# Hybrid decoder layer on eight cores: the second half of the V projection is computed one head at a time, between the units of the QK projection

## The chip, the cores and the metric

The kernel runs on one Trainium2 chip, on 8 cores. Each core takes one batch element (`BATCH` = 8) and runs the same program; no core waits for another. The metric is the device time in microseconds of the slowest core, as the median of the runs.

## The reference, cut to what matters

One layer: RMS norm, one combined input projection, two groups of heads, one output projection. Group A is a gated linear recurrence and is not touched. Group B is differential attention with 8 heads. The change concerns how `zv`, the V projection, gets its turn:

```python
h = rms_norm(x, norm_gain[l])                 # (8, 4096, 1024)
z = jnp.einsum("bsd,de->bse", h, w_in[l])
zq = z[..., OFF_Q:OFF_K].reshape(bsz, s, ATT_HEADS, 2, HEAD_DIM)
zk = z[..., OFF_K:OFF_V].reshape(bsz, s, ATT_HEADS, 2, HEAD_DIM)
zv = z[..., OFF_V:OFF_ATT_G].reshape(bsz, s, ATT_HEADS, V_DIM)   # 8 heads of 128
g_att = z[..., OFF_ATT_G:D_IN]
q = rms_norm(zq, q_norm_gain[l])              # per head component of 64
k = rms_norm(zk, k_norm_gain[l])
att = diff_attention(q, k, zv, rel_bias, lam) # (softmax1 - lam softmax2) v, causal
att = rms_norm(att, subln_gain[l]) * (1.0 - lam_init)
y_att = att.reshape(bsz, s, ATT_WIDTH) * jax.nn.silu(g_att)
mix = jnp.concatenate([y_lru, y_att], axis=-1)
x = x + jnp.einsum("bse,ed->bsd", mix, w_out[l])
```

## The kernel before

The program is a list of operations, each with the tiles that it reads and writes. A small scheduler (`Sched`) keeps one queue per engine in the order in which the Python code calls `op`, and puts a semaphore wait in front of an operation for each other engine or DMA on whose last writer or reader it depends. So the order on each engine is the order of the code, and a matmul group that is to overwrite a PSUM bank waits there until the last reader of the bank is done; what stands behind it on TensorE waits too.

The stages in order of time:

- Input (0 to 116 us): `x` is loaded, normalised and transposed into `xT`, 8 tiles of 128 channels by 4096 tokens in bf16, kept in SBUF to the end of the attention.
- Group A (116 to 609 us): 32 units of the recurrence; their results go to the scratch tensor `mixscr` in DRAM.
- Group B (609 to 2382 us): a loop over the 8 heads `h`, below.
- Output projection (2382 us to the end): `mixscr` and `w_out` are read back and multiplied (L726).

One head of group B has two phases. The first is the projection phase. It has 16 units, 8 blocks of 512 tokens for Q and 8 for K. A unit is split in two calls. `ip1` does 8 matmuls of 128x512 (helper `proj_fm`, L309; the weights are those of the head, `wh`, which alternate between two buffers) into a PSUM bank, and squares the result on ScalarE (L522). `ip2`, called after the next unit's `ip1`, sums the squares over the head's channels with one matmul (L529) into another bank; ScalarE takes Ln (L531) and Exp (L533) of it, and VectorE multiplies the first bank by that (L536) and writes Q or K. Only this last step sets the unit's first bank free. Banks come from `nbank(NB_IP)`, which hands out the banks 0 to 6 in turn (`NB_IP` = 7; bank 7 belongs to the transposes of `tail3`). Then 8 gate units follow (L309 again, Tanh on ScalarE, L558 on VectorE).

The second phase is the attention: 144 steps over blocks of keys. A step is the two score matmuls (L585, L587; near the diagonal also the bias matmuls L591, L593), Exp on ScalarE (L598), and up to 8 matmuls of 128x129 with the probabilities as weights and `Vc` as the moving operand (L613), which add up in the banks 4, 5 and 6. At the end of each block of queries `tail1` copies these banks out (L624) and works on the copies (L626 to L636); `tail2` (ScalarE L642, L644, VectorE L647) and `tail3` (TensorE transposes L658, VectorE L663, one store) are called some steps later. For the last block of a head they are carried over into the next head's projection phase: the list `carry` is emptied one entry at a time after the units 3 and 4.

`Vc` holds V for four heads at a time: 32 token blocks by 4 slots by 130 columns, of which the last two are ones. It is filled by `vgroup`, called 32 times at the start of head 0 (heads 0 to 3) and 32 times at the start of head 4 (heads 4 to 7), ahead of the QK units. A `vgroup` is 8 matmuls with 128 tokens of `xT` as weights and 512 columns of `wv` as the moving operand (L506), and one VectorE copy of the bank into the four slots (L509). The second 512 columns of `wv` are loaded at head 1 (`load_wv(1)`, L184, on the POOL queue behind `load_wh`).

Of the kernel before, what the change touches and what calls it, by code (L numbers as in the profile page):

```python
# [18 lines left out]
OFF_LX, OFF_LG, OFF_Q, OFF_K, OFF_V, OFF_AG = 0, 1024, 2048, 3072, 4096, 5120  # L19
# [11 lines left out]
class Sched:  # L31
# [9 lines left out]
    def op(self, eng, fn, reads=(), writes=(), dma=None, ndma=1):  # L41
        o = _Op()
        o.eng = eng
        o.fn = fn
        o.signal = False
        o.value = 0
        o.ndma = ndma
        o.dom = ("dma", dma) if dma is not None else eng
        deps = dict(self.bar)

        def add(d):
            if d is None:
                return
            k = d.dom
            if k not in deps or deps[k].idx < d.idx:
                deps[k] = d

        for r in reads:
            add(self.lastw.get(r))
        for r in writes:  # L60
            add(self.lastw.get(r))
            for d in self.lastr.get(r, {}).values():
                add(d)
        lst = self.domops.setdefault(o.dom, [])
        o.idx = len(lst)
        lst.append(o)
        for r in writes:
            self.lastw[r] = o
            self.lastr[r] = {}
        for r in reads:  # L70
            self.lastr.setdefault(r, {})[o.dom] = o
        o.deps = list(deps.values())
        self.q[eng].append(o)
        return o
# [42 lines left out]
def build(stop=None, dbg=False):  # L117
# [6 lines left out]
    win_d = dram("w_in", [D, DIN], F32, "ExternalInput")  # L124
# [31 lines left out]
    ps = nc.alloc_psum_tensor("ps", [128, 8, 512], F32)  # L156

    xT = sb([128, 8, S], BF16)
# [15 lines left out]
    wv = sb([128, 8, 512], BF16, at_top)  # L174
# [8 lines left out]
    def load_wv(g):  # L183
        op("pool", lambda e, g=g: [e.dma_start(out=wv[:], in_=win_d[:, OFF_V + g * 512:OFF_V + (g + 1) * 512].rearrange("(k p) n -> p k n", p=128))],  # L184
           writes=["wv"], dma="wv")
# [5 lines left out]
    op = sch.op  # L191

    def col(t, c):
# [24 lines left out]
       reads=["rbaug", "e1s"], writes=[("ps", 0)])  # L218
# [3 lines left out]
       reads=["vrow_d"], writes=["hk8"], dma="hk8")  # L222
    for h in range(8):
        b = h % 4
        op("pe", lambda e, h=h, b=b: e.matmul(ps[:, b, 0:256], jmat, hk8[:, h, :], start=True, stop=True),
           reads=["hk8", "cst"], writes=[("ps", b)])
        op("dve", lambda e, h=h, b=b: e.tensor_copy(out=biasT[:, h, :], in_=ps[:, b, 0:256]),
           reads=[("ps", b)], writes=["biasT"])
# [6 lines left out]
       reads=["lamv"], writes=["lprod"])  # L235
    op("dve", lambda e: e.tensor_tensor(out=lprod[:, 64:128], in0=lamv[:, 128:192], in1=lamv[:, 192:256], op=ALU.mult),
       reads=["lamv"], writes=["lprod"])
# [3 lines left out]
       reads=["sm_ls"], writes=["sm_le"])  # L241
    op("dve", lambda e: e.tensor_tensor(out=col(small, SM_LS + 4), in0=col(small, SM_LS + 2), in1=col(small, SM_LS + 3),
                                        op=ALU.subtract), reads=["sm_le"], writes=["sm_l"])
# [3 lines left out]
       reads=["cvec"], writes=["sm_t0"])  # L247
    op("act", lambda e: e.activation(out=small[:, SM_T0 + 8:SM_T0 + 16], in_=small[:, SM_T0:SM_T0 + 8], func=AF.Ln, bias=1.0),
       reads=["sm_t0"], writes=["sm_t1"])
# [15 lines left out]
    for tg in range(8):  # L265
# [3 lines left out]
            out=buf[:], in_=x_d[tg * 512:(tg + 1) * 512, :].rearrange("(j p) d -> p j d", p=128))],  # L269
           writes=bk, dma="xa%d" % (tg % 3))  # L270
        for j in range(4):
            tb = tg * 4 + j
            op("act", lambda e, buf=buf, j=j, tb=tb: e.activation(out=sqj[:], in_=buf[:, j, :], func=AF.Square,
                                                                  accum_out=col(small, SM_SS + tb)),
               reads=[bk[j]], writes=["sqj", ("ss", tg)])
# [4 lines left out]
        for j in range(4):  # L280
            tb = tg * 4 + j
            if j < 3:
                op("act", lambda e, buf=buf, j=j, tb=tb: e.activation(out=buf[:, j, :], in_=buf[:, j, :], func=AF.Copy,
                                                                      scale=col(small, SM_RSTD + tb)),
                   reads=[bk[j], ("rstd", tg)], writes=[bk[j]])
            else:
                op("dve", lambda e, buf=buf, j=j, tb=tb: e.tensor_scalar(out=buf[:, j, :], in0=buf[:, j, :], scalar1=col(small, SM_RSTD + tb),
                                                                         scalar2=1.0, op0=ALU.mult, op1=ALU.mult),
                   reads=[bk[j], ("rstd", tg)], writes=[bk[j]])
        for c in range(8):  # L290
            def tr(e, buf=buf, c=c):
# [7 lines left out]
               reads=[("ps", c), "cvec"], writes=[("xT", c, tg)])  # L299
# [15 lines left out]
    def nbank(n=8, lo=0):  # L315
        b = lo + bankc[0] % n
        bankc[0] += 1
        return b
# [135 lines left out]
    Vc = sb([128, 32, 4, 130], BF16, at)  # L454
# [5 lines left out]
    NB_IP = 7  # L460
    zsq = [sb([128, 512], BF16, at) for _ in range(NZ)]
    rq = [sb([128, 512], F32, at) for _ in range(NZ)]
    NPT = 4
    pt = [sb([128, 2, 512], BF16, at) for _ in range(NPT)]
# [17 lines left out]
        op("pool", lambda e: [e.dma_start(out=wo_q[wq][:], in_=wout_d[512 * wq:512 * (wq + 1), :].rearrange("(k p) n -> p k n", p=128))],  # L482
           writes=[("wo", wq)] + wo_res[wq], dma="wo%d" % wq)

    op("dve", lambda e: e.memset(Vc[:, :, :, 128:130], 1.0), writes=["Vc"])

    zi = [0]
    carry = []
# [1 line left out]
    for h in range(8):  # L490
# [1 line left out]
            load_wh(h + 1)  # L492
        w = wh[h % 2]
        wres = ("wh", h % 2)
        vgroups = []
        if h == 1:
            load_wv(1)
        if h % 4 == 0:

            def vgroup(tb):  # L500
                bk_ = nbank(NB_IP)

                def fv(e):
                    r = None
                    for k in range(8):
                        r = e.matmul(ps[:, bk_, :], xT[:, k, tb * 128:(tb + 1) * 128], wv[:, k, :], start=(k == 0), stop=(k == 7))  # L506
                    return r
                op("pe", fv, reads=["wv"] + [("xT", k, tb // 4) for k in range(8)], writes=[("ps", bk_)])
                op("dve", lambda e: e.tensor_copy(out=Vc[:, tb, :, 0:128], in_=ps[:, bk_, :].rearrange("p (a b) -> p a b", a=4)),  # L509
                   reads=[("ps", bk_)], writes=["Vc"])  # L510
            for tb_ in range(32):
                vgroup(tb_)
        units = [(which, tc) for which in (0, 1) for tc in range(8)]
        st = {}

# [24 lines left out]
        for ui in range(len(units) + 1):  # L540
            if ui < len(units):
                ip1(*units[ui])
            if ui >= 1:
                ip2(*units[ui - 1])
            if ui >= 3 and carry:
                carry.pop(0)()
        while carry:
            carry.pop(0)()
        while vgroups:
            vgroup(vgroups.pop(0))  # L550
        for tc in range(8):
            i2 = zi[0] % NZ
            zi[0] += 1
# [3 lines left out]
               reads=[("ps", b1)], writes=[("rq", i2)])  # L557
            op("dve", lambda e, tc=tc, i2=i2, b1=b1: e.scalar_tensor_tensor(out=sgT[:, tc * 512:(tc + 1) * 512], in0=rq[i2][:], scalar=1.0,  # L558
                                                                           in1=ps[:, b1, :], op0=ALU.add, op1=ALU.mult),
               reads=[("ps", b1), ("rq", i2)], writes=[("sg", tc)])  # L560
# [3 lines left out]
        hv = h % 4  # L564
# [36 lines left out]
        def s_pv(i, hv=hv):  # L601
            qc, kb = steps[i]
            j0 = max(0, kb - 4 * qc)
            p_ = pt[i % NPT]

            def fpv(e):
                r = None
                for j in range(j0, 4):
                    for comp in range(2):
                        a = j * 2 + comp  # L610
                        bank = 4 + a // 3
                        o0 = (a % 3) * 129
                        r = e.matmul(ps[:, bank, o0:o0 + 129], p_[:, comp, j * 128:(j + 1) * 128], Vc[:, kb, hv, 0:129],  # L613
                                     start=(kb == 0 and a % 3 == 0), stop=(kb == 4 * qc + j), skip_group_check=True)
                return r
            op("pe", fpv, reads=[("pt", i % NPT), "Vc"], writes=[("ps", 4), ("ps", 5), ("ps", 6)])

        def tail1(qc, ts_):
            accs, rden, ot, ssq = accs2[ts_], rden2[ts_], ot2[ts_], ssq2_[ts_]
# [55 lines left out]
        i = 0  # L675
# [32 lines left out]
    for tc in range(8):  # L708
# [3 lines left out]
           reads=[("mixd", i) for i in range(16)], writes=[mres], dma="mixc%d" % (tc % 2))  # L712
        for j in range(4):
            tb = tc * 4 + j
# [3 lines left out]
               writes=[("xres", tb % 2)], dma="xres%d" % (tb % 2))  # L718
            for half in range(2):
                bk_ = nbank()  # L720

                for wq in range(4):
# [8 lines left out]
                    out=orr[:, half * 512:(half + 1) * 512], in0=ps[:, bk_, :], in1=xr[:, half * 512:(half + 1) * 512], op=ALU.add),  # L731
                   reads=[("ps", bk_), ("xres", tb % 2)], writes=[("ores", tb % 2)])
            st = op("act", lambda e, orr=orr, tb=tb: [e.dma_start(out=out_d[tb * 128:(tb + 1) * 128, :], in_=orr[:])],
                    reads=[("ores", tb % 2)], writes=[("outd", tb)], dma="ores%d" % (tb % 2))
# [110 lines left out]
```

How the kernel before makes its waits and increments, by code:

```python
    def emit(self, name, eng, sems):  # L99
        waited = {}
        for o in self.q[name]:
            for d in o.deps:
                if self._skip(o, d):
                    continue
                if waited.get(d.dom, 0) >= d.value:
                    continue
                eng.wait_ge(sems[d.dom], d.value)
                waited[d.dom] = d.value
            r = o.fn(eng)
            if isinstance(o.dom, tuple):
                for i in r:
                    i.then_inc(sems[o.dom], 16)
            elif o.signal:
                r.then_inc(sems[o.dom], 1)
```

## Time and profile before

| what | value |
|---|---|
| time, median of 2 runs | 2648.93 us (2641.51 to 2656.34) |
| time of the profiled execution | 2638.62 us |
| its span on the slowest core (core 7) | 2637.1 us, so 1.5 us lie around it |
| spans of the 8 cores | 2610.3 to 2637.1 us |
| mean granted TensorE clock, cores | 0.953 to 0.962 |
| TensorE busy | 2241.2 us (85%) |
| ScalarE busy | 1752.1 us (66%) |
| VectorE busy | 1133.4 us (43%) |
| chain that ended last, TensorE's share | 59% |

Times are microseconds, means of one instruction are nanoseconds. "PE" is TensorE's matmuls, "PEld" its weight loads, which run beside them; "DVE" is VectorE, "ACT" ScalarE. A matmul's duration runs from its first column in to its last result out, so matmuls that follow each other overlap, and the pitch of a group comes from the distance of the starts. A row of the timeline may merge several instructions of a line: its time is then from the first start to the last end. What stands in brackets is the idle time of the engine just before, and what ended it.

### The profile page before, as it was taken

The page shows a single profiled execution, that of the slowest core. Times are in us where ns is not written, and L with a number is a line of the kernel's source. Part 1 is how long each engine was busy: PE and PEld are TensorE (multiplying, and loading weights), DVE is VectorE, ACT ScalarE, POOL GpSimd, SP SyncE. Part 2 cuts the span into 40 slices and gives each one's busy share as a digit, 9 for nine tenths or more (in the row PEclk, how much of TensorE's full clock was granted, in tenths as well). Part 3 has the DMA queues.
Part 4 walks back from the last instruction along what each step waited for, and adds up shares of the span by engine and source line. Part 5 has one row for each costly group of instructions (what it writes and reads, how often), then busy time and mean ns, then how long its engine had stood idle before and what let it go on. Part 6 is the DMA issues. An engine that isn't in the chain of part 4 may idle for free.

```text
span 2637.1 us, 47819 instructions; the slowest of 8 cores (2610.3 to 2637.1 us)
## 1 busy us (share of the span) xinstructions
PE 2241.2 (85%) x17138; PEld 1252.7 (48%) x17138; DVE 1133.4 (43%) x2556; ACT 1752.1 (66%) x2268; POOL 41.3 (2%) x52
## 2 busy tenths in 40 slices
PE   3577777767989989989989998998899889986999
PEld 3433233323456455456555545555555554552444
DVE  4568787884342343342343334234325324321111
ACT  4577787771688778778868547886887887880000
POOL 0000000000000000000000000000000000000000
PEclk7699998998999999999999999999999999997999
DMA  5511111301100000010010001001000003005665
GB/s 181 120 21 26 27 29 25 56 17 21 19 19 7 11 14 8 3 21 6 5 19 8 3 3 20 7 5 18 9 5 5 7 5 53 9 7 161 207 224 191
DMA packets 91668, 105.68 MB, mean 40 GB/s; under 512 B 44803, under 2 KB 72748, under 8 KB 91436
## 3 DMA queue, kind: packets, MB, share of 16 engines
q1 hardware_dynamic: 40748, 68.53, 8.1%
q0 software_dynamic: 46080, 17.30, 6.2%
q10 hardware_dynamic: 4608, 16.78, 1.6%
q8 instruction: 142, 2.33, 0.4%
q14 instruction: 90, 0.74, 0.1%
HBM read 86.34 MB, written 33.57 MB: 45 GB/s over the span
## 4 chain that ended last, share of the span: by engine, by line
PE 59%; DVE 19%; ACT 10%; issue 7%; DMA 4%; DVEq 1%; ACTq 0%; SPq 0%; POOL 0%
PE ps L613 15%; PE ps L309 14%; PE ps L585 9%; PE ps L726 7%; PE ps L506 4%; PE ps L591 3%; DVE t L624 3%; ACT t L598 3%; DMA t<-mixscr 3%; DVE t L632 2%; PE ps L593 2%; DVE t L392 2%; DVE t L636 2%; PE ps L388 1%; DVE t L630 1%
## 5 line engine op out<-in xcount | busy, mean ns | idle before, releaser
L598 ACT ACTIVATE t<-ps 128x1024 bf16<-128x1024 f32 (+3 forms) x1152 | 1025.0, 966 | 162.8 <-PE ps L593 95.0
L613 PE MATMUL ps<-t,t 128*128 128x129 bf16 x8448 | 677.1, 224 | 15.4 <-DVE t L624 14.5
L309 PE MATMUL ps<-t,t 128*128 128x512 bf16 x2560 | 606.3, 392 | 20.3 <-DMA t<-w_in 15.3
L613 PEld LDWEIGHTS ps<-t,t 128*128 128x128 bf16 x8448 | 514.2, 99 | 195.6 <-issue 190.6
L585 PE MATMUL ps<-t,t 64*128 64x512 bf16 (+3 forms) x1152 | 422.4, 367 | 111.4 <-ACT t L598 104.7
L587 PE MATMUL ps<-t,t 64*128 64x512 bf16 (+3 forms) x1152 | 429.1, 373 | 0.0
L309 PEld LDWEIGHTS ps<-t,t 128*128 128x128 bf16 x2560 | 257.1, 101 | 342.9 <-issue 64.4
L624 DVE COPY t<-ps 128x387 f32<-128x387 f32 (+1 forms) x192 | 99.0, 516 | 614.6 <-PE ps L613 601.0
L726 PE MATMUL ps<-woq,t 128*128 128x512 bf16 x1024 | 227.3, 385 | 24.1 <-DMA t<-mixscr 24.1
L585 PEld LDWEIGHTS ps<-t,t 64*128 64x128 bf16 x1152 | 106.8, 93 | 254.1 <-issue 153.8
L522 ACT ACTIVATE t<-ps 128x512 bf16<-128x512 f32 x128 | 76.3, 596 | 187.3 <-PE ps L309 174.1
L726 PEld LDWEIGHTS ps<-woq,t 128*128 128x128 bf16 x1024 | 101.1, 99 | 150.2 <-issue 33.8
L536 DVE SCALAR_TENSOR_TENSOR t<-ps,t,t 128x512 bf16<-128x512 f32 x128 | 95.7, 750 | 149.7 <-PE ps L309 102.3
L591 PE MATMUL ps<-t,t 128*128 128x256 bf16 (+1 forms) x624 | 138.2, 259 | 0.0
L593 PE MATMUL ps<-t,t 128*128 128x256 bf16 (+1 forms) x624 | 135.2, 254 | 0.0
L730 DVE TENSOR_TENSOR t<-ps,t 128x512 f32<-128x512 f32 x64 | 44.3, 692 | 207.1 <-PE ps L726 207.1
L506 PE MATMUL ps<-t,t 128*128 128x512 bf16 x512 | 112.2, 382 | 19.2 <-DMA mixscr<-t 19.2
L587 PEld LDWEIGHTS ps<-t,t 64*128 64x128 bf16 x1152 | 106.8, 93 | 0.0
L647 DVE TENSOR_SCALAR t<-t,t 128x128 f32<-128x128 f32 x256 | 73.3, 286 | 73.7 <-ACT t L644 52.5
L632 DVE SCALAR_TENSOR_TENSOR t<-t,t,t 128x128 f32<-128x128 f32 x256 | 90.0, 352 | 27.8 <-DVE t L630 0.5
L388 PE MATMUL ps<-t,t 128*128 128x512 bf16 x256 | 63.8, 393 | 44.9 <-DVE t L378 22.8
L400 ACT ACT_TABLE_LOAD x32 | 41.1, 1283 | 91.1 <-PE ps L398 91.1
(99 smaller groups left out, 1974.9 us busy)
## 6 DMA issues: line engine op xcount, KB each, us to landing
t<-x SPq DMA_DIRECT2D x8, 2048.0 KB, 9.0
t<-mixscr SPq DMA_DIRECT2D x8, 2048.0 KB, 12.4
t<-x SPq DMA_DIRECT2D x32, 512.0 KB, 5.9
out<-t ACTq DMA_DIRECT2D x32, 512.0 KB, 5.6
t<-w_in POOLq DMA_DIRECT2D x40, 256.0 KB, 7.5
mixscr<-t SPq DMA_DIRECT2D x32, 256.0 KB, 2.4
mixscr<-t SPq DMA_DIRECT2D x64, 128.0 KB, 2.1
woq<-w_out POOLq DMA_DIRECT2D x4, 1024.0 KB, 12.7
```

Source lines behind the costliest of these rows:

```text
L309: r = e.matmul(ps[:, bank, :], wt[:, widx, k, :], xT[:, k, tc * 512:(tc + 1) * 512], start=(k == 0), stop=(k == 7))
L506: r = e.matmul(ps[:, bk_, :], xT[:, k, tb * 128:(tb + 1) * 128], wv[:, k, :], start=(k == 0), stop=(k == 7))
L536: op("dve", lambda e: e.scalar_tensor_tensor(out=dst[:, tc * 512:(tc + 1) * 512], in0=ps[:, b1, :], scalar=gsc, in1=rq[i2][:], op0=ALU.mul ...
L585: e.matmul(ps[:, sb_, c0:512], kT[0:64, kb * 128:(kb + 1) * 128], qT[0:64, qc * 512 + c0:(qc + 1) * 512], start=True, stop=not near, skip_ ...
L587: r = e.matmul(ps[:, sb_ + 1, c0:512], kT[64:128, kb * 128:(kb + 1) * 128], qT[64:128, qc * 512 + c0:(qc + 1) * 512], start=True, stop=not ...
L591: e.matmul(ps[:, sb_ + comp, cc0:cc0 + wdt], identb[:], bhi[:, h, bc0:bc0 + wdt], start=False, stop=False, skip_group_check=True)
L593: r = e.matmul(ps[:, sb_ + comp, cc0:cc0 + wdt], identb[:], blo[:, h, bc0:bc0 + wdt], start=False, stop=True, skip_group_check=True)
L598: op("act", lambda e: e.activation(out=p_[:, :, c0:512], in_=ps[:, sb_:sb_ + 2, c0:512], func=AF.Exp), reads=sres, writes=[("pt", i % NPT)])
L613: r = e.matmul(ps[:, bank, o0:o0 + 129], p_[:, comp, j * 128:(j + 1) * 128], Vc[:, kb, hv, 0:129], start=(kb == 0 and a % 3 == 0), stop=(k ...
L624: op("dve", lambda e, bnk=bnk, n=n: e.tensor_copy(out=accs[:, bnk * 387:bnk * 387 + n * 129], in_=ps[:, 4 + bnk, 0:n * 129]), reads=[("ps" ...
L632: op("dve", lambda e, j=j: e.scalar_tensor_tensor(out=ot[:, j, :], in0=av[:, 2 * j + 1, 0:128], scalar=rden[:, 2 * j + 1:2 * j + 2], in1=o ...
L726: r = e.matmul(ps[:, bk_, :], m[:, ei, j * 128:(j + 1) * 128], wo_q[ei // 4][:, ei % 4, half * 512:(half + 1) * 512], start=(ei == 0), sto ...
```

## The change

The 32 calls of `vgroup` at head 4 go. In their place the heads 1 to 4 each compute V for one later head, `h + 3`, into the slot `(h - 1) % 4`, which the head before has just finished reading. Eight pieces (`vpiece`) per head are put behind the units 1, 3, 5, ..., 15 of the QK loop. A piece is 32 matmuls with 128 tokens of `xT` as weights and 128 columns of `wv` as the moving operand: four token blocks side by side in one PSUM bank, taken from the same `nbank(NB_IP)` as the units' banks, and one VectorE copy into the slot. The 128 columns of `wv` for it are loaded at the start of each of these heads, and the dependency on `Vc` is split by slot. Head 0 and the heads 5 to 7 keep their instructions.

```diff
-        vgroups = []
-        if h == 1:
-            load_wv(1)
-        if h % 4 == 0:
-
+        vq = []
+        if h == 0:
             def vgroup(tb):
...
-                   reads=[("ps", bk_)], writes=["Vc"])
+                   reads=[("ps", bk_)], writes=[("Vc", s_) for s_ in range(4)])
             for tb_ in range(32):
                 vgroup(tb_)
+        elif h <= 4:
+            hv_n = h + 3
+            slot = (h - 1) % 4
+            op("pool", lambda e, hv_n=hv_n: [e.dma_start(out=wv[:, :, 0:128],
+                                                         in_=win_d[:, OFF_V + hv_n * 128:OFF_V + (hv_n + 1) * 128].rearrange("(k p) n -> p k n", p=128))],
+               writes=["wv"], dma="wv")
+
+            def vpiece(g, slot=slot):
+                bk_ = nbank(NB_IP)
+
+                def fv(e):
+                    r = None
+                    for t4 in range(4):
+                        tb = 4 * g + t4
+                        for k in range(8):
+                            r = e.matmul(ps[:, bk_, t4 * 128:(t4 + 1) * 128], xT[:, k, tb * 128:(tb + 1) * 128], wv[:, k, 0:128],
+                                         start=(k == 0), stop=(k == 7), skip_group_check=True)
+                    return r
+                op("pe", fv, reads=["wv"] + [("xT", k, g) for k in range(8)], writes=[("ps", bk_)])
+                op("dve", lambda e: e.tensor_copy(out=Vc[:, 4 * g:4 * g + 4, slot, 0:128], in_=ps[:, bk_, :].rearrange("p (a b) -> p a b", a=4)),
+                   reads=[("ps", bk_)], writes=[("Vc", slot)])
+            vq = [lambda g=g: vpiece(g) for g in range(8)]
...
             if ui >= 3 and carry:
                 carry.pop(0)()
+            if ui % 2 == 1 and vq:
+                vq.pop(0)()
         while carry:
             carry.pop(0)()
-        while vgroups:
-            vgroup(vgroups.pop(0))
+        while vq:
+            vq.pop(0)()
...
-            op("pe", fpv, reads=[("pt", i % NPT), "Vc"], writes=[("ps", 4), ("ps", 5), ("ps", 6)])
+            op("pe", fpv, reads=[("pt", i % NPT), ("Vc", hv)], writes=[("ps", 4), ("ps", 5), ("ps", 6)])
```

Two places on TensorE show what moves. The line numbers of the changed kernel are its own: its L548 is L529 of before, its L679 is L658, its L525 is the piece.

The first is TensorE in head 1, from the units 3 and 4 on, in the kernel before. `t_43` is `xT`, `t_106` the weights of head 1, `t_46` the matrix that sums the squares, `t_107` to `t_110` the squares of four units in turn, `t_44` the identity and `t_129` the rows that `tail3` transposes:

```order
L529 MATMUL ps<-t_110,t_46 128x512 [waits dve,act]
L658 MATMUL ps<-t_44,t_129 128x128 [waits dve]
L658 MATMUL ps<-t_44,t_129 128x128 x3
L309 MATMUL ps<-t_43,t_106 128x512 x8
L529 MATMUL ps<-t_107,t_46 128x512 [waits act]
L309 MATMUL ps<-t_43,t_106 128x512 x8
L529 MATMUL ps<-t_108,t_46 128x512 [waits dve,act]
```

The same place in the changed kernel; `t_54` is `wv`:

```order
L525 MATMUL ps<-t_54,t_43 128x128 [waits dve]
L525 MATMUL ps<-t_54,t_43 128x128 x31
L309 MATMUL ps<-t_43,t_106 128x512 x8
L548 MATMUL ps<-t_110,t_46 128x512 [waits act]
L679 MATMUL ps<-t_44,t_129 128x128 [waits dve]
L679 MATMUL ps<-t_44,t_129 128x128 x3
L309 MATMUL ps<-t_43,t_106 128x512 x8
L548 MATMUL ps<-t_107,t_46 128x512 [waits act]
L525 MATMUL ps<-t_54,t_43 128x128 [waits dve]
L525 MATMUL ps<-t_54,t_43 128x128 x31
```

Before, the transposes of `tail3` stood right behind a unit's sum; now a piece and a unit's 8 matmuls stand between the point where `tail2` was queued and these transposes. Every second unit has 32 narrow matmuls behind it, and each piece from the second on has a wait for VectorE in front.

The second place is the start of head 4 in the kernel before, TensorE from the last matmuls of head 3's attention on (`t_53` is head 4's `wh`):

```order
L613 MATMUL ps<-t_102,t_118 128x129 [waits act]
L613 MATMUL ps<-t_102,t_118 128x129
L506 MATMUL ps<-t_54,t_43 128x512 [waits d_wv]
L506 MATMUL ps<-t_54,t_43 128x512 x23
...
L506 MATMUL ps<-t_54,t_43 128x512 [waits dve]
L506 MATMUL ps<-t_54,t_43 128x512 x7
L309 MATMUL ps<-t_43,t_53 128x512 [waits dve,d_wh0]
L309 MATMUL ps<-t_43,t_53 128x512 x7
```

In the changed kernel the rows of L506 are gone from there, and the units of head 4 follow at once, with pieces between them as in the heads 1 to 3.

## Rows read from the trace of the kernel before

**Rows 1.** Page, the chain that ended last: shares of the span, by engine.

```profile
PE 59%; DVE 19%; ACT 10%; issue 7%; DMA 4%; DVEq 1%; ACTq 0%; SPq 0%; POOL 0%
```

**Rows 2.** Groups, 600 to 2381 us: busy us, mean ns, idle before, releasers.

```profile
L585 PE MATMUL ps<-t,t 64*128 64x512 bf16 (+3 forms) x1152 | 422.4, 367 | 111.4 <-ACT t L598 104.7 <-DVE t L558 6.1
```

**Rows 3.** Busy us by stretch: PE, PEld, DVE, ACT, POOL; clock, DMA share, GB/s.

```profile
868.00:916.50 48.50, 45.92 (x214) 20.47 (x212) 23.84 (x49) 33.09 (x58) 0.00 (x0) 1.00 0.01 4
880.00:901.00 21.00, 21.00 (x101) 9.52 (x99) 7.89 (x11) 16.82 (x30) 0.00 (x0) 1.00 0.02 7
1489.50:1544.80 55.30, 55.30 (x259) 25.09 (x258) 26.83 (x52) 0.00 (x0) 0.00 (x0) 1.00 0.00 1
```

**Rows 4.** Timeline, head 1, one unit of the QK projection: start us, us, instruction.

```profile
881.78 0.38 PE L529 MATMUL ps<-t,t 128*128 128x512 bf16 x1
882.00 1.89 PE L309 MATMUL ps<-t,t 128*128 128x512 bf16 x8
882.04 0.60 ACT L522 ACTIVATE t<-ps 128x512 bf16<-128x512 f32 x1 [2.51 <-PE ps L309]
882.54 0.59 ACT L531 ACTIVATE t<-ps 128x512 f32<-128x512 f32 x1
883.22 0.63 ACT L533 ACTIVATE t<-t 128x512 f32<-128x512 f32 x1
883.73 0.38 PE L529 MATMUL ps<-t,t 128*128 128x512 bf16 x1
883.95 0.75 DVE L536 SCALAR_TENSOR_TENSOR t<-ps,t,t 128x512 bf16<-128x512 f32 x1 [2.81 <-ACT t L533]
```

**Rows 5.** Chain that ended last, head 4's V block: start us, us, what.

```profile
1489.70 55.27 PE ps L506 x256
```

**Rows 6.** Groups from 1489.5 to 1544.8 us: VectorE's copy of V.

```profile
L509 DVE CAST t<-ps 128x512 bf16<-128x512 f32 x31 | 21.4, 692 | 26.0 <-PE ps L506 25.2 <-DVE t L509 0.9
```

**Rows 7.** Page, groups: the narrow matmuls of the attention.

```profile
L613 PE MATMUL ps<-t,t 128*128 128x129 bf16 x8448 | 677.1, 224 | 15.4 <-DVE t L624 14.5
```

**Rows 8.** Timeline, attention of head 0, the same narrow matmuls.

```profile
837.42 1.84 PE L613 MATMUL ps<-t,t 128*128 128x129 bf16 x16 [0.25 <-DVE t L624]
...
847.32 0.63 PE L613 MATMUL ps<-t,t 128*128 128x129 bf16 x8
847.88 0.39 PE L585 MATMUL ps<-t,t 64*128 64x512 bf16 x1
```

**Rows 9.** Timeline, starts of the projection phases of heads 1 and 2.

```profile
867.81 3.61 PE L309 MATMUL ps<-t,t 128*128 128x512 bf16 x16
868.07 1.76 DVE L624 COPY t<-ps 128x387 f32<-128x387 f32 x3 [20.53 <-PE ps L613]
...
874.85 1.41 DVE L536 SCALAR_TENSOR_TENSOR t<-ps,t,t 128x512 bf16<-128x512 f32 x2
875.74 1.89 PE L309 MATMUL ps<-t,t 128*128 128x512 bf16 x8 [0.21 <-DVE t L536]
...
1075.19 3.61 PE L309 MATMUL ps<-t,t 128*128 128x512 bf16 x16 [1.59 <-DVE t L624]
```

**Rows 10.** Timeline, TensorE's idle times in the projection phases of heads 1, 2 and 4.

```profile
879.59 0.63 PE L658 MATMUL ps<-t,t 128*128 128x128 f32 x4 [1.75 <-DVE t L647]
902.21 0.38 PE L529 MATMUL ps<-t,t 128*128 128x512 bf16 x1 [0.62 <-ACT t L522]
1087.32 0.63 PE L658 MATMUL ps<-t,t 128*128 128x128 f32 x4 [2.47 <-DVE t L647]
1556.58 0.63 PE L658 MATMUL ps<-t,t 128*128 128x128 f32 x4 [2.12 <-DVE t L647]
1557.05 2.95 PE L309 MATMUL ps<-t,t 128*128 128x512 bf16 x8
1562.40 0.38 PE L529 MATMUL ps<-t,t 128*128 128x512 bf16 x1
```

**Rows 11.** Page, DMA issues of the weights: queue, KB each, us to landing.

```profile
t<-w_in POOLq DMA_DIRECT2D x40, 256.0 KB, 7.5
```

More of the change, by code:

```diff
@@ L483, in load_wo @@
            writes=[("wo", wq)] + wo_res[wq], dma="wo%d" % wq)
-    op("dve", lambda e: e.memset(Vc[:, :, :, 128:130], 1.0), writes=["Vc"])
+    op("dve", lambda e: e.memset(Vc[:, :, :, 128:130], 1.0), writes=[("Vc", s_) for s_ in range(4)])
     zi = [0]
```

## The prediction

> **What bounds the kernel now.** I read the page's chain first: TensorE has 59% of it [rows 1]. But the share is a mean over stages, so I asked for groups in the stretch of group B. In the attention, TensorE's score matmuls wait 104.7 us for the Exp of L598 [rows 2]: that phase is ScalarE's, and TensorE work saved there would buy little. The busy time by stretch shows that the projection phase is of the other kind [rows 3]: in the steady part of head 1 (880 to 901 us) TensorE is busy 21.0 of 21.0 us, ScalarE 16.8, VectorE 7.9. In the whole phase (868 to 916.5) TensorE is busy 45.9 of 48.5. In head 4's V block it is busy all the time and ScalarE does nothing. So both the place that the work leaves and the places that it goes to are bound by TensorE, and there is little idle time to hide it in. Last I read one unit in the timeline [rows 4]: TensorE's pitch is 1.95 us (L529 at 881.78 and at 883.73), 0.22 for the sum and 1.73 for the 8 matmuls, which is 216 ns per 512 columns, all at a granted clock of 1.00, the 2.4 GHz level.
>
> **The change part by part.**
>
> *Removed:* the 256 matmuls of head 4's V block, 55.3 us on the chain [rows 5], with nothing beside them that anyone waits for. -55.3. The 32 copies of 692 ns [rows 6] were hidden and stay hidden.
>
> *Added:* 4 heads x 8 pieces x 32 matmuls of 128 columns, each with its own weight load. The arithmetic is the same, but four times as many loads go with it. The nearest rows are the matmuls of 128x129 with fresh weights in the attention: one lasts 0.22 us [rows 7], eight take 0.63 from first start to last end [rows 8], so the pitch is (0.63 - 0.22) / 7 = 58.6 ns. A piece is 32 x 58.6 = 1.875 us, 32 pieces 60.0 us. From below: a quarter of the wide matmul's 216 ns is 54 ns, or 1.73 us a piece (55.3 in all). From above: the next group starts 0.56 us after the eight, 70 ns each, 2.24 us a piece (71.7), though that holds the change to 64-row matmuls, and a piece has none inside. I take 58.6. +60.0.
>
> *The piece's bank.* Banks are handed out in turn, 7 of them. Before, a unit takes two, and bank n + 7 is asked for three and a half units later. Now two units and a piece take five. Counting from the bank of an odd unit u: its own, the sum of u-1, the piece, unit u+1, the sum of u, unit u+2, the sum of u+1, and then the next piece gets u's bank again. That bank is free only when VectorE has multiplied it. From the start of a unit's sum to the end of that multiplication the timeline has 881.78 to 883.95 + 0.75, which is 2.92 us [rows 4]; ScalarE's Square of the next unit, Ln and Exp lie in between. The release costs 0.14 more: a multiplication from 874.85 ends at 875.60, and TensorE starts at 875.74 [rows 9]. That makes 3.06 us. In the meantime TensorE has only a sum, 8 matmuls and a sum to do, 1.95 + 0.22 = 2.17. So the piece waits 0.89 us, and with it the unit behind it, and this repeats, since everything in the pair shifts alike. The first piece of a head has no such predecessor; for the third one the transposes of `tail3` (0.47 us, from 1556.58 to 1557.05 [rows 10]) lie in between and leave 0.42. Per head 6 x 0.89 + 0.42 = 5.8, four heads +23.0. The bounds of this term are nothing (if the release came 0.9 us earlier than in the rows) and 23 plus a few; a slower piece doesn't change it, since the piece is not between the sum of u and the wait.
>
> *Idle time that is filled.* In each head TensorE waits for VectorE's L647 before the transposes: 1.75, 2.47 and 2.12 us in heads 1, 2 and 4, head 3 like head 1 [rows 10], 8.1 in all. Now a piece and its wait (1.875 + 0.89 = 2.76 us) stand between `tail2` and `tail3`: filled. The last sum of a head waits 0.62 for its Square, four times 2.5; the eighth piece now stands in front of it: filled. Two waits of 0.21 for L536 in heads 1 and 3 go too [rows 9]. These ten idle times are counted from the end of a matmul of 0.38 us, the pitch from its start is 0.22, so each is worth 0.16 more, 1.6. And in head 4 the stretch from 1557.05 to 1562.40 takes 5.35 us for two units of 1.95, with the matmuls at half pitch after the long wait: 1.5. Sum: -(8.1 + 2.5 + 0.4 + 1.6 + 1.5) = -14.1.
>
> *Bank at a head's start.* A head now takes 48 banks, not 40, in heads 1 to 4. Counted through, heads 1 to 4 began on banks 0, 5, 3, 1 and now begin on 0, 6, 5, 4. The banks 4 to 6 hold the last block's sums until `tail1` has copied them. Head 2's wait for bank 5 is 1.59 us [rows 9]; three copies take 1.76 us from 0.26 on, so bank 6 costs about 2.2 and bank 4 about 0.9. 2.2 + 1.6 + 0.9 - 1.6 = +3.1. Behind that wait stands all of TensorE's phase, and ScalarE waits for it.
>
> *Loads.* `wv` comes in four loads of 256 KB, each behind the `load_wh` for the next head, which is released when the head before ends its gates. Loads of this kind land in 7.5 us [rows 11]; from there an attention of some 150 us lies ahead of the first piece (heads 1 and 2 start 207 us apart [rows 9], of which the projection has 48.5). Nothing; without that cover a load would cost some 10 us.
>
> *VectorE's order.* The copy of a piece (0.69) stands between two multiplications. VectorE has 7.9 of 21 us of work there, and the copy is done before the next multiplication's Exp is. The split of `Vc` by slot releases nothing: the readers of the old slot are on TensorE, ahead in order. Both at nothing.
>
> **Sum:** -55.3 + 60.0 + 23.0 - 14.1 + 3.1 = +16.7 us. On the profiled execution's 2638.6 us that is 2655; on the median of the two runs, 2648.9, which is 10 us above it, it is 2666. I forecast the middle, 2661, slower by 0.6%: no change, since a measurement of this kernel can tell about 2% from none.
>
> **The rivals.**
>
> *A. No bank wait.* If the multiplication comes out earlier, or ScalarE's order shifts in its favour, the 23.0 fall away and -6 remains: 2638, between 2632 and 2643. For it: ScalarE has 4 us of 21 free, and while TensorE does a piece ScalarE catches up. Against: in rows 4 ScalarE's chain has no backlog that could shrink; it is latency.
>
> *B. The weight load sets the pitch.* If four times as many loads don't hide behind 128 columns in a long run, the price per matmul is what the attention's narrow ones cost over all: 677.1 us busy for 8448, 80 ns [rows 7]. 32 x 80 = 2.56 us a piece, 82.0 in all: +38.7, about 2683. Against: eight in a row run at 58.6, and the sixteen after a wait at (1.84 - 0.22) / 15 = 108 ns are twice 54 [rows 8], as columns at the 1.2 GHz level would be, not loads. The Trainium skill ("TensorE: Matmul & The Clock Gate", Back-to-back issue gap) speaks for B: it gives 81 ns per matmul of 128 columns in a sustained stream with loads, against some 56 for one by itself. By that rule the pieces would take 83 us. The trace's eight in a row are on the side of the second figure; no run of 32 is in it.
>
> *C. The other side: the clock falls.* The bank waits put seven short idle times into each projection phase. After the 2.12 us in head 4 the 8 matmuls took 2.95 instead of 1.89 us [rows 10], so the clock was at 1.2 GHz for some 5 us. If that becomes the rule, the units (64 x 1.95 us) and the pieces (60 us) have up to 185 us to lose; half of it makes +109, about 2753. The limit of 2% is crossed once a fifth of these phases runs at 1.2 GHz. Against: after 1.75 and 2.47 us the granted clock stayed at 1.00, and the new waits are 0.9. The Trainium skill (the same page, A second HAM failure mode: psum-queue depth-cycling) describes such short idle times between groups as a cause of repeated falls; rows 3 show none in heads 1 to 3.
>
> *D. It doesn't do what it says.* The order on TensorE shows the 256 gone and the pieces in place, so I leave this at nothing.
>
> **How the numbers follow.** The mechanism forecast 0.70, A 0.13, B 0.11, C 0.05, anything else 0.01. The likeliest case's own range, with a piece between 1.73 and 2.24 us, is +12 to +28, so 2651 to 2677. The range for 8 in 10 reaches into A below and to B above: 2641 to 2682. Faster by over 2% would need -53 us, and with 60 us of new work against 55.3 + 14.1 no case above gives it: 0.01. Slower by over 2% is C and the tail of B: 0.06. Within 2%: 0.93.
>
> **What would show it.** In the changed profile: L506 with 256 matmuls left; L525 with a pitch of 58 ns, so pieces of about 1.9 us; TensorE waiting in front of L525 for VectorE's multiplication (L555), 28 times, 24 of them about 0.9 us; no wait of over 0.3 us in front of the transposes; starts of heads 2 to 4 waiting 2.2, 1.6 and 0.9 us for L624's counterpart; the projection phase of head 1 up to its last sum longer by about 17.6 us. It would be wrong if L525 had no wait in front, if the pieces took 2.5 us or more, or if the clock in 868 to 930 us were well under 1.00.

## The result, and the profile after

| | before | changed |
|---|---|---|
| median of all runs of the comparison | 2649.48 us (42 runs) | 2656.88 us (43 runs) |
| ratio to before, 95% interval | | 1.0051 (1.0032 to 1.0071) |
| projection phases of heads 1 to 4, sum | 255.7 us (253.8 to 258.7) | 269.6 us (268.2 to 271.7) |
| projection phases of heads 5 to 7, sum | 151.7 us | 151.9 us |
| the eight attentions, sum | 1249.3 us | 1249.8 us |

The change makes the kernel slower by 0.5%, 13.5 us on 2640 with an interval of 8 to 19, within the 2% of the verdict. The medians are over all runs, those in the chip's slower state included, and the ratio is over the fast runs alone, so the 7.4 us between the medians are not the change. The last three rows are worked out from the starts of the instructions in the traces, as means over the 8 cores (ranges in brackets): a projection phase runs from the last narrow matmul of one attention to the first score matmul of the next. They say where the time went: +13.9 us in heads 1 to 4, and nothing in the rest of group B. Head by head the phases were 48.6, 51.8, 50.4 and 104.8 us and are 65.7, 68.4, 68.2 and 67.3. Apart from steps of about 1.7 us (see the last section) these phases repeat from core to core within 0.4 us, while whole runs differ by 10 us and more; so I compare the kernels below by them.

The rows are those of core 7, the core of the rows of before. First the waits of TensorE from 850 to 1600 us: who waited, for whom, us in total, times, longest.

```profile
PE ps L606 <- ACT t L619: 40.9, 62, 1.5
PE ps L525 <- DVE t L555: 19.4, 28, 1.0
PE ps L634 <- DVE t L645: 5.9, 18, 0.7
PE ps L309 <- DVE t L645: 4.8, 3, 2.1
PE ps L606 <- DVE t L579: 0.9, 1, 0.9
```

The second row is the new one: 28 waits of a piece (L525) for VectorE's multiplication (L555). The transposes (L679) are in no row any more; they were the largest idle times of before [rows 10]. The fourth row is the three starts on a bank that the attention still holds, where before had one [rows 9]. The last row was larger before: in the same view 3 waits of a score matmul for L558, 3.4 us in all, the longest 1.8. The forecast has no term for it.

The timeline of head 1 has the beginning and, a few pairs on, the steady part; it answers to [rows 4] and [rows 9].

```profile
873.21 1.95 PE L525 MATMUL ps<-t,t 128*128 128x128 bf16 x32
...
879.79 1.95 PE L525 MATMUL ps<-t,t 128*128 128x128 bf16 x32 [0.74 <-DVE t L555]
...
883.52 0.60 PE L679 MATMUL ps<-t,t 128*128 128x128 f32 x4
883.96 1.89 PE L309 MATMUL ps<-t,t 128*128 128x512 bf16 x8
...
886.37 1.95 PE L525 MATMUL ps<-t,t 128*128 128x128 bf16 x32 [0.31 <-DVE t L555]
...
892.95 1.95 PE L525 MATMUL ps<-t,t 128*128 128x128 bf16 x32 [0.74 <-DVE t L555]
894.73 1.89 PE L309 MATMUL ps<-t,t 128*128 128x512 bf16 x8
895.00 0.69 DVE L529 CAST t<-ps 128x512 bf16<-128x512 f32 x1 [0.25 <-PE ps L525]
896.46 0.38 PE L548 MATMUL ps<-t,t 128*128 128x512 bf16 x1
896.67 1.89 PE L309 MATMUL ps<-t,t 128*128 128x512 bf16 x8
898.40 0.38 PE L548 MATMUL ps<-t,t 128*128 128x512 bf16 x1
898.62 0.75 DVE L555 SCALAR_TENSOR_TENSOR t<-ps,t,t 128x512 bf16<-128x512 f32 x1 [2.93 <-ACT t L552]
899.52 1.95 PE L525 MATMUL ps<-t,t 128*128 128x128 bf16 x32 [0.74 <-DVE t L555]
```

Read it from the sum at 896.46. The multiplication of that unit ends at 898.62 + 0.75 = 899.37, and the piece starts at 899.52, 3.06 us behind the sum. TensorE had been through its own work at 898.40 + 0.22 = 898.62. The gap is 0.90 us; the bracket says 0.74, because it counts from the end of a matmul whose last results come 0.16 later. The third piece waits 0.31, for the transposes stand in front of it. From piece to piece it is 6.57 us; two units and a piece alone would be 5.68.

The starts of heads 2, 3 and 4:

```profile
1092.10 3.61 PE L309 MATMUL ps<-t,t 128*128 128x512 bf16 x16 [2.12 <-DVE t L645]
...
1314.70 3.61 PE L309 MATMUL ps<-t,t 128*128 128x512 bf16 x16 [1.59 <-DVE t L645]
...
1537.51 3.61 PE L309 MATMUL ps<-t,t 128*128 128x512 bf16 x16 [1.09 <-DVE t L645]
```

And busy time by stretch (columns as in [rows 3]): the phase of head 1, and its steady part.

```profile
868.00:936.50 68.50, 63.61 (x501) 36.35 (x499) 29.51 (x58) 35.06 (x62) 0.67 (x1) 1.00 0.01 3
893.00:921.00 28.00, 25.02 (x232) 15.61 (x233) 9.48 (x13) 14.53 (x26) 0.00 (x0) 1.00 0.01 1
```

A steady part in which TensorE was busy 21.0 of 21.0 us is now one in which it is busy 25.0 of 28.0, at a granted clock of 1.00 as before.

### The profile page after: what moved, and what is told of

Its sections match the earlier page's. It is cut to its first block, busy times and chain, and to the rows that moved or that the text cites. A ratio compares the mean times of both kernels' runs of the same rounds, so it can differ in the third digit from the quotient of the medians.

```text
span 2671.9 us, 49176 instructions; the slowest of 8 cores (2629.2 to 2671.9 us)
## 1 busy us (share of the span) xinstructions
PE 2272.9 (85%) x17792; PEld 1293.9 (48%) x17906; DVE 1132.8 (42%) x2556; ACT 1752.6 (66%) x2268; POOL 43.8 (2%) x55
## 4 chain that ended last, share of the span: by engine, by line
PE 59%; DVE 19%; ACT 9%; issue 7%; DMA 4%; DVEq 1%; ACTq 0%; SPq 0%; POOL 0%
PE ps L634 15%; PE ps L309 15%; PE ps L606 9%; PE ps L747 6%; DVE t L645 3%; PE ps L612 3%; DMA t<-mixscr 3%; ACT t L619 3%; PE ps L503 3%; PE ps L525 2%; DVE t L653 2%; PE ps L614 2%; DVE t L657 2%; DVE t L392 2%; PE ps L388 2%
## 5 line engine op out<-in xcount | busy, mean ns | idle before, releaser
L309 PE MATMUL ps<-t,t 128*128 128x512 bf16 x2483 | 613.7, 400 | 28.5 <-DMA t<-w_in 15.4
L606 PEld LDWEIGHTS ps<-t,t 64*128 64x128 bf16 x1152 | 106.8, 93 | 252.6 <-issue 152.4
L555 DVE SCALAR_TENSOR_TENSOR t<-ps,t,t 128x512 bf16<-128x512 f32 x128 | 95.9, 751 | 192.9 <-ACT t L552 150.5
L388 PE MATMUL ps<-t,t 128*128 128x512 bf16 x251 | 68.2, 417 | 37.4 <-DVE t L378 27.4
L552 ACT ACTIVATE t<-t 128x512 f32<-128x512 f32 x128 | 80.6, 630 | 12.3 <-ACT t L550 0.7
## 6 DMA issues: line engine op xcount, KB each, us to landing
t<-mixscr SPq DMA_DIRECT2D x8, 2048.0 KB, 12.9
woq<-w_out POOLq DMA_DIRECT2D x4, 1024.0 KB, 13.2
```

The lines of the kernel that those rows point to most:

```text
L309: r = e.matmul(ps[:, bank, :], wt[:, widx, k, :], xT[:, k, tc * 512:(tc + 1) * 512], start=(k == 0), stop=(k == 7))
L388: r = e.matmul(ps[:, b3, :], dgw[c % 2][:, j, :], B[nm][:, o_ + q * 512:o_ + (q + 1) * 512], start=(j == 0), stop=(j == 3))
L555: op("dve", lambda e: e.scalar_tensor_tensor(out=dst[:, tc * 512:(tc + 1) * 512], in0=ps[:, b1, :], scalar=gsc, in1=rq[i2][:], op0=ALU.mul ...
L606: e.matmul(ps[:, sb_, c0:512], kT[0:64, kb * 128:(kb + 1) * 128], qT[0:64, qc * 512 + c0:(qc + 1) * 512], start=True, stop=not near, skip_ ...
```

## The experiments

Eight kernels were run. The first four test the bank wait from four sides, the others the two fixes, the price of a piece and the order. The sums of the phases of heads 1 to 4 (255.7 us before, 269.6 changed) are the measure, with the ratio to before where it was timed in rounds.

### Eight banks in turn

```diff
-    NB_IP = 7
+    NB_IP = 8
```

> The changed kernel with one number changed: the projection phases hand out 8 PSUM banks in turn, not 7, so the next piece gets a bank that was released one allocation earlier. TensorE's instructions and their order are those of the changed kernel, so are VectorE's copies. If the 0.9 us in front of a piece is the wait for the bank of the unit three back (my theory), the 28 waits go but for nothing over 0.3 us, the projection phases of heads 1 to 4 (last matmul of one attention to first score matmul of the next) fall from 269.5 us in sum to about 242, and heads 5 to 7 from 151.5 to about 146, because all heads now start on bank 0 and don't meet the attention's banks: some 33 us less than the changed kernel and 15 to 19 less than the kernel before (ratio to it about 0.993). If the narrow matmuls or VectorE's copies between the multiplications are what costs (rival), the waits in front of the pieces stay and the sum of heads 1 to 4 stays above 262.

Measured: 241.7 us in heads 1 to 4 on every core, 146.3 in heads 5 to 7, ratio 0.9899 (0.9860 to 0.9938). No piece waits, and TensorE's waits in core 2's phases come down to one group besides the attention's own:

```profile
PE ps L679 <- DVE t L668: 1.8, 4, 0.4
```

That takes 27.9 us off heads 1 to 4 with the same instructions in the same order, so neither the narrow matmuls nor the copies are the cost; the bank is. By the pitch, 23.9 us are gone in front of the pieces and 5.3 at the starts of heads 2 to 4, and 2.4 are back in front of the transposes (core 7 of the changed kernel; in the mean over the cores its stretches of low clock add 1.2). One thing in this kernel is not the layer's arithmetic: the transposes of `tail3` write bank 7, and with 8 banks from 0 on, unit 4 of the heads 5 to 7 has its products in that bank until its multiplication. So one block of Q in these heads is computed from the wrong values. The instructions and semaphores are unaffected; the seventh experiment does without it.

### The pieces in a row

```diff
-            if ui % 2 == 1 and vq:
+            if False:
                 vq.pop(0)()
```

> The changed kernel, but the 8 pieces of a head stand in a row behind the QK units, ahead of the gate units; same pieces, same loads, same 7 banks. A piece's bank then was last used by a copy or a multiplication long done. By my theory the interleaving costs 5.8 us a head in bank waits and gives back 2.9 us of filled idle time, so in a row the four phases take about 258 us in sum (between 255 and 261), 11 us less than interleaved and 2 more than before; the idle times in front of the transposes (1.75 to 2.5 us) are back and no piece waits over 0.3 us. If the narrow shape itself is dear (rival: weight loads set the pitch in a long run of 256), the sum stays at 265 or more. If interleaving is a gain that something else hides, it rises above 269.5.

Measured: 260.8 us (260.2 to 261.9), ratio 1.0017 (0.9972 to 1.0063). The idle times are back and no piece waits (waits of TensorE in core 2, 700 to 1680 us, then its timeline):

```profile
PE ps L679 <- DVE t L668: 8.1, 4, 2.1
PE ps L548 <- ACT t L541: 3.1, 5, 0.6
PE ps L309 <- DVE t L645: 2.9, 2, 1.8
```

```profile
908.62 0.38 PE L548 MATMUL ps<-t,t 128*128 128x512 bf16 x1 [0.62 <-ACT t L541]
908.91 14.45 PE L525 MATMUL ps<-t,t 128*128 128x128 bf16 x256
```

A run of 256 narrow matmuls takes 14.45 us: (14.45 - 0.22) / 255 = 55.8 ns each. The shape is not dear. The sum is 8.8 us under that of the interleaved pieces, where I expected 11, and near the upper end of my range. Head 1, where no bank is held at the start, has the difference pure: 63.0 against 65.7, so 2.7 us, and by my terms 5.8 - 3.1 = 2.7. In heads 2 to 4 the long idle times, now back, are followed by falls of the clock on some cores (below). Without these the four phases are 63.0, 65.2, 64.6 and 64.1 us, 256.9 in sum; against the shortest of the changed kernel, 268.2, that is the 11 us expected.

### Eight banks without pieces

```diff
-    NB_IP = 7
+    NB_IP = 8
```

(in the kernel before)

> The kernel before with 8 banks in turn instead of 7, nothing else. Its units need no more than 7 in the steady part, so by my theory only the waits at the heads' starts and ends go: heads 1 to 4 from 255.6 to about 250 us in sum, heads 5 to 7 from 151.5 to 146, some 11 us in all (ratio about 0.996). It splits the gain of the 8-bank pieces into what the banks give without pieces and what the pieces give: I expect the 8-bank pieces to be 7 us faster than this. If bank waits play no part (rival), it is within 2 us of before.

Measured: 252.6 us (250.4 to 253.7) and 148.0 in heads 5 to 7, so 6.8 us less, ratio 0.9944 (0.9908 to 0.9981). The waits at the starts of the heads go, but in the mean the phases didn't come down as far as I expected (250 and 146). The shortest of each head are 48.7, 49.0, 48.7 and 103.9 us, which is the 250 expected, and core 6 has 250.4. On the other cores single phases are 1.7 us longer, each with a stretch at the 1.2 GHz level behind the idle time in front of the transposes (2.2 us, in head 2 2.6); head 7 has it on all cores. These idle times stay (core 2):

```profile
PE ps L658 <- DVE t L647: 9.3, 4, 2.6
```

Against this kernel the pieces with 8 banks are 12.6 us faster in all heads (241.7 + 146.3 against 252.6 + 148.0), not 7. Of these, 1.7 us lie in heads 5 to 7, which have no pieces, and some 2 more in heads 1 to 4 are the 1.7-us steps; 8.7 are left between the shortest phases (250.4 and 241.7). So with enough banks interleaving is a gain: the pieces fill idle time, and nothing is given back. As above, unit 4 has its products in bank 7 when the transposes write it, here in heads 1 to 7.

### Six banks without pieces

```diff
-    NB_IP = 7
+    NB_IP = 6
```

(in the kernel before)

> The kernel before with 6 banks in turn, nothing else. There are no pieces in it, so if the wait of the changed kernel is one for banks, it must appear here in front of the units: bank n + 6 is asked for 2.17 us after the sum that starts the 3.06 us to the release. I expect waits of 0.75 us (0.9 by the pitch) for VectorE's multiplication in front of about every second unit from the 7th on, each projection phase some 4.8 us longer, heads 1 to 7 together 23 to 27 us longer than 407, the run 1.0 to 1.2% slower. If the changed kernel's wait came from the copies or the narrow matmuls (rival), nothing of this shows and the time is that of before.

Measured: 274.4 us in heads 1 to 4, 164.3 in heads 5 to 7, ratio 1.0110 (1.0022 to 1.0198). Core 2's timeline has the wait of the changed kernel to the digit, in a kernel without a piece:

```profile
892.17 1.89 PE L309 MATMUL ps<-t,t 128*128 128x512 bf16 x8 [0.74 <-DVE t L536]
893.89 0.38 PE L529 MATMUL ps<-t,t 128*128 128x512 bf16 x1
894.11 1.89 PE L309 MATMUL ps<-t,t 128*128 128x512 bf16 x8
895.83 0.38 PE L529 MATMUL ps<-t,t 128*128 128x512 bf16 x1
896.96 1.89 PE L309 MATMUL ps<-t,t 128*128 128x512 bf16 x8 [0.74 <-DVE t L536]
```

The mechanism is confirmed, the size of this run was under-forecast: 31.3 us in heads 1 to 7, not 23 to 27. Part of what I left out lies early in a phase: in head 1 a sum and a unit ahead of the transposes wait for L536 too (0.54 and 0.17 us by the bracket, core 1). Another part is the other end of a phase, where the last gate units can lie in the banks of the first scores:

```profile
PE ps L585 <- DVE t L558: 6.5, 4, 1.9
```

The kernel before has this row too, with 3.4 us in 3 waits. In front of a phase's first score matmul, by the distance of the starts, heads 1 to 7 lose 5.8 us here and 4.0 before, so this explains about 2 us; the rest of the difference is not taken apart.

### The pieces before the sum

```diff
+            if ui % 2 == 1 and vq:
+                vq.pop(0)()
             if ui >= 1:
                 ip2(*units[ui - 1])
             if ui >= 3 and carry:
                 carry.pop(0)()
-            if ui % 2 == 1 and vq:
-                vq.pop(0)()
```

> The changed kernel with 7 banks, but a piece stands in front of the sum of the unit before it instead of behind it. It tests whether another place in the order does without the wait. By my theory it can't: two units and a piece take five banks in 5.7 us, whatever the order, and a bank is held from its unit's matmuls to 3.06 us behind the sum. The wait moves from the pieces to the units behind them (about 0.6 us, 0.7 by the pitch, in front of every second unit from the 7th on), and the transposes get their 2 us back: heads 1 to 4 between 266 and 273 us in sum, as the changed kernel's 269.5. If the place of the piece is what matters (rival), the sum falls below 255.

Measured: 269.0 us (267.7 to 271.3), against 269.6. The wait moves from the pieces to every second unit behind them, and the transposes wait again (core 2, timeline, then waits from 700 to 1680 us):

```profile
896.70 1.89 PE L309 MATMUL ps<-t,t 128*128 128x512 bf16 x8 [0.47 <-DVE t L555]
898.42 1.95 PE L525 MATMUL ps<-t,t 128*128 128x128 bf16 x32
900.21 0.38 PE L548 MATMUL ps<-t,t 128*128 128x512 bf16 x1
```

```profile
PE ps L309 <- DVE t L555: 11.3, 24, 0.5
PE ps L679 <- DVE t L668: 7.4, 4, 1.9
```

So another place of the piece does not save the time: how often banks are asked for stays the same, and with it the loss. There is no ratio to before for this kernel.

### The pieces on a bank of their own

```diff
+        bankc[0] = 0
...
             def vpiece(g, slot=slot):
-                bk_ = nbank(NB_IP)
+                bk_ = 7
```

> The changed kernel with all pieces on bank 7, which the units never use, 7 banks in turn for the units, the counter set to 0 at each head's start. The units' banks are then handed out as in the kernel before, and a piece waits only for the copy of the piece before it, done 3 us earlier. Expected: no wait over 0.1 us in front of pieces or units; the transposes, which use bank 7 too, wait for the second piece's copy, which stands behind L668 on VectorE, so about 1.0 to 1.2 us in front of them in each of heads 1 to 4; 61.1 us a phase, 244 in sum, 2.5 us more than the version with 8 banks in turn; ratio to before about 0.994. If the pieces held the units up in another way than by taking their banks (rival), waits in front of the units remain and the sum is above 250.

Measured: 60.9 us in each of heads 1 to 4 on every core, 243.7 in sum, 145.8 in heads 5 to 7, ratio 0.9929 (0.9891 to 0.9966). The one wait left is the forecast one, the transposes for the copy of the piece before them (L530 in this kernel):

```profile
PE ps L680 <- DVE t L530: 3.7, 4, 0.9
```

### Eight banks where the pieces are, seven elsewhere

```diff
+        bankc[0] = 0
+        NB_IP = 8 if 1 <= h <= 4 else 7
```

> The changed kernel with the bank counter set to 0 at each head's start, 8 banks in turn in heads 1 to 4 (where the pieces are) and 7 in the others. No unit's bank 7 is live here when the transposes of tail3 write bank 7. By my theory all waits in front of pieces are gone and no head starts on a bank that the attention still holds: heads 1 to 4 about 242 us in sum against 269.5 of the changed kernel, heads 5 to 7 about 146 against 151.5, the run 33 us faster than the changed kernel and 19 us faster than before (ratio about 0.993, between 0.988 and 0.996), faster than both kernels. If the gain seen with 8 banks came from the overwritten unit and not from the banks (rival), it falls back to above 262 in heads 1 to 4.

Measured: 60.4 us in each of heads 1 to 4 on every core, 241.7 in sum, 145.8 in heads 5 to 7, ratio 0.9884 (0.9837 to 0.9931). The phases match the first experiment, so the overwritten unit had no part in its gain. The phases account for 19.9 us against the kernel before, and the attentions for another 3.5 (1245.8 against 1249.3; I did not look for the cause of these). The whole ratio, 1.2% less, is some 7 us more than that and within its interval. This version beats both kernels, the one before by less than the 2% of the verdict: the phases of heads 1 to 4 are 10% shorter than the changed kernel's and 5% shorter than before's. In core 1's timeline (lines moved by 2: L527 is the piece, L681 the transposes):

```profile
881.29 1.89 PE L309 MATMUL ps<-t,t 128*128 128x512 bf16 x8
883.02 0.38 PE L550 MATMUL ps<-t,t 128*128 128x512 bf16 x1
883.24 1.95 PE L527 MATMUL ps<-t,t 128*128 128x128 bf16 x32
885.02 1.89 PE L309 MATMUL ps<-t,t 128*128 128x512 bf16 x8
886.75 0.38 PE L550 MATMUL ps<-t,t 128*128 128x512 bf16 x1
887.57 0.63 PE L681 MATMUL ps<-t,t 128*128 128x128 f32 x4 [0.44 <-DVE t L670]
```

The piece follows its unit's sum at once, and the unit behind it starts 1.78 us later. What is left in front of the transposes is 0.44 us.

### Every piece twice

```diff
-                    for t4 in range(4):
+                    for t4 in (0, 1, 2, 3, 0, 1, 2, 3):
```

(on top of the version just shown)

> The version with 8 banks in heads 1 to 4 and 7 in the others, with every piece's 32 matmuls issued twice into the same bank (the second time writes the same sums again). That doubles the suspected cost of the pieces and nothing else. If TensorE's time is paid in full in these phases, 32 x 32 x 55.8 ns = 57 us are added, less the 0.4 us in front of the transposes that the longer pieces cover: heads 1 to 4 about 297 us in sum against 242. If the narrow matmuls hide in part (rival: the phase has slack), less than 50 us are added; if weight loads hold up a run of 64, as in the rule of 81 ns, 83 us or more.

Measured: 74.1 us a phase, 296.3 in sum. 54.6 us are added, and the four waits of 0.44 (0.60 by the pitch) are gone: 54.6 + 2.4 = 57.0 for 1024 matmuls, 55.7 ns each. In the chain that ended last, on core 2, a double piece is

```profile
875.85 3.57 PE ps L527 x64
```

So in these phases each narrow matmul is paid in full, at a pitch of 55.8 ns. By the 81 ns of the Trainium skill ("TensorE: Matmul & The Clock Gate", Back-to-back issue gap) it would have been 83 us; this run does not agree.

## Why the prediction was right, point by point

The forecast was +16.7 us; the phases show +13.9 and the comparison +13.5. By its steps:

- *Removed, 55.3:* the V block of head 4 is gone. That it was paid in full can't be split from the rest of head 4's phase, whose change (104.8 to 67.3, -37.5, in the mean over the cores) was -38.2 by my terms.
- *Added, 60.0:* mis-sized. The pitch is 55.8 ns, not 58.6, and 32 pieces take 57.2 us. I had taken the mean distance in a group of eight that follows another shape: its first distance is 66 ns, the others 57 (129 columns). Twice the pieces and the run of 256 give the number without that. These 2.8 us are as large as the whole difference between forecast and result, but only because the errors below cancel.
- *Bank waits, 23.0:* 24 waits of 0.90 and 4 of 0.47 would be 23.5; one of the 24 is longer, and 19.4 us by the brackets with 28 times 0.16 are 23.9. The count, the place, the releaser and the 3.06 us to the release are as worked out; the runs with 8 and with 6 banks show the cause.
- *Idle time filled, 14.1:* no wait in front of the transposes or the last sum is left. The 1.5 us of half pitch in head 4 are those of core 7; four of the eight cores have them. Seen in head 1, which rose by 17.1 us: 8 x 1.79 + 5.9 - 3.1.
- *Head starts, +3.1:* waits of 2.12, 1.59 and 1.09 us against 1.59 before, +3.2, and with the 0.16 that each bracket leaves out +3.5.
- *Loads and VectorE's order at nothing:* L525 waits for no DMA, and its only releaser is L555.
- *Ends of the phases, not in the forecast:* before, head 3's last gate unit was handed bank 0, and the first score matmul waited there for L558:

```profile
1331.23 0.37 PE L585 MATMUL ps<-t,t 64*128 64x512 bf16 x1 [1.79 <-DVE t L558]
```

It starts 2.17 us behind the last gate matmul, where 0.31 is the distance without a wait. With 48 banks a head that unit has bank 3, and the distance is 0.31. With 0.1 us from head 2 this makes -2.0. I had counted the banks through for the starts of the heads and not for their ends.

With the measured sizes the sum is -55.3 + 57.2 + 23.9 - 14.1 + 3.5 - 2.0 = +13.2. Core 7, from which all these are read, went from 255.5 to 268.4 us, +12.9. The mean over the cores, +13.9, is 1.0 higher because the 1.7-us steps fall on other cores and heads after the change. So the mechanism was right, and that the forecast came within 3 us is in part luck: 2.8 and 2.0 us too much, 0.9 and 0.4 too little.

The rivals: A (no bank wait) is the kernel with 8 banks, not this one. B (weight loads set the pitch) fell: runs of 32, 64 and 256 have 55.8 ns. By the Trainium skill ("TensorE: Matmul & The Clock Gate", Back-to-back issue gap) a sustained stream has 81 ns; the measurement decides, and it is at the page's figure for a matmul by itself, some 56. C (the clock falls because of the waits) did not come about: the granted clock is 1.00 over the phase of head 1 with all seven waits in it, and over the phases of heads 2 to 4 of core 7. Three readings under C went too far. Rows 3 show head 1 and not heads 2 and 3 (the same view gives 1.00 for these too). In head 4 the granted clock was 0.53 from 1557.5 to 1561.0 us, so the low level lasted some 3.5 us, not 5. And the 1.00 behind 2.47 us holds for core 7: on cores 2, 3, 5 and 6 a stretch at the 1.2 GHz level follows that idle time.

Where did the expected benefit of interleaving go? It was there: 12.6 us of idle time filled, and 1.5 us of head 4's low clock. It was given back as 23.9 us of waits for banks, which the same edit brought in by taking a fifth bank out of a rotation that had just enough for four.

## What to carry to other kernels

When work is put between the steps of a pipeline, count the buffers that it takes out of the rotation: a buffer's time from its first write to its release (3.06 us of it, here, are the chain behind the sum) must be shorter than the time in which the rotation comes round. Give the inserted work its own buffer or lengthen the rotation with it, and check what else uses the added buffer while its content is live. Idle time on the bounding engine can then be filled: 8 pieces, 14.3 us, made the phase of head 1 only 11.8 us longer (48.6 to 60.4).

## What the runs showed of the hardware that was not expected

Narrow matmuls of 128 columns, each with new weights, run at 55.8 ns over 256 in a row, a quarter of the wide ones' 216 ns and 2 more. Splitting a wide matmul in four costs 3% on TensorE here.

The clock didn't mind many short waits, but it fell behind single longer ones. The waits of 0.74 us left the granted clock at 1.00, while some phases come in lengths 1.7 us apart from core to core: heads 2, 4 and 7 of the kernel before, heads 2, 3 and 7 of the changed one (67.9 or 69.6 us in head 2). The longer ones have a stretch at the 1.2 GHz level. Wherever a phase of heads 1 to 7 has one in the traces here, a single idle time of 1.6 to 2.6 us lies at most 1.5 us ahead of it, but not every such idle time is followed by one (2.12 us in head 4 of the kernel before: on 4 cores of 8). An example is the start of head 2 of the changed kernel, behind 2.12 us, on core 4 (columns as above, clock 0.76 in this stretch):

```profile
1088.00:1095.00 7.00, 4.88 (x16) 1.89 (x17) 5.23 (x20) 0.60 (x1) 0.00 (x0) 0.76 0.00 0
```

In the version with 8 and 7 banks, with no idle time over 1.8 us in them, all 56 phases of heads 1 to 7 on 8 cores are of one length each, 60.4 or 48.6 us. That the idle time causes the fall is read from where they stand, and was not tried by itself.
